# Pairing rate products with half of the out-gate products on TensorE, and moving a residual's square sums and the conditioning columns between engines and panels

**Profiler page.** The page is one execution under the profiler, slowest core; times in us unless marked ns, Lnnn a source line. Parts: engine busy times, 40 slices in busy tenths (PEclk is TensorE's granted clock), DMA queues, the critical chain, the costliest instruction groups (busy, mean ns, idle before and its releaser), DMA issues.

```text
span 1350.5 us, 20607 instructions
## 1 busy us (share of the span) xinstructions
PE 1338.2 (99%) x8808; PEld 1094.4 (81%) x8808; DVE 846.9 (63%) x1139; ACT 489.5 (36%) x767; POOL 138.2 (10%) x153
## 2 busy tenths in 40 slices
PE   9999999999999999999999999999999999999998
PEld 6588988987888888898788888888888787888886
DVE  7377757755467556574665764656666346786654
ACT  6343153042253343444421322313353234344323
POOL 1023114130020110002100000000002111000000
PEclk9999999999999999999999999999999999999999
DMA  5121011023222333122355542222222423122262
GB/s 194 47 78 48 20 48 63 20 95 140 94 94 94 114 124 122 63 94 94 140 188 187 187 157 108 101 93 95 94 94 88 131 101 119 70 81 76 94 172 94
DMA packets 42988, 138.96 MB, mean 103 GB/s; under 512 B 4857, under 2 KB 8569, under 8 KB 42768
## 3 DMA queue, kind: packets, MB, share of 16 engines
q1 hardware_dynamic: 33984, 114.57, 24.7%
q0 software_dynamic: 4864, 17.47, 3.6%
q10 hardware_dynamic: 4048, 5.59, 1.2%
HBM read 131.85 MB, written 2.10 MB: 99 GB/s over the span
## 4 chain that ended last, share of the span: by engine, by line
PE 94%; DVE 2%; DMA 2%; ACT 1%; issue 1%; ACTq 0%; DVEq 0%
PE bank L494 92%; PE bank L497 2%; DMA w_raw<-panels 1%; DVE w_lo L1613 1%; DMA xT<-x 1%; DVE tmp L1613 0%; ACT w_hi L1007 0%; DVE opA_lo L1621 0%; ACT scores L1007 0%; ACT opB_hi L1007 0%; DVE scores L1613 0%; DVE tmp L1621 0%; DVE P L1784 0%; ACT opA_hi L1007 0%; DVE x_tokens L1621 0%
## 5 line engine op out<-in xcount | busy, mean ns | idle before, releaser
L1613 DVE TENSOR_TENSOR w_lo<-w_raw,w_hi 128x1024 fp32r<-128x1024 f32 (+1 forms) x209 | 262.2, 1254 | 330.2 <-ACT w_hi L1007 329.7
L494 PE MATMUL bank<-opA_hi,w_hi 128*128 128x512 f32 x984 | 396.2, 403 | 4.0 <-DVE opA_lo L1621 1.7
L494 PE MATMUL bank<-opA_hi,w_lo 128*128 128x512 f32 x984 | 389.1, 395 | 0.0
L494 PE MATMUL bank<-opA_lo,w_hi 128*128 128x512 f32 x984 | 387.8, 395 | 0.0
L1007 ACT ACTIVATE w_hi<-w_raw 128x1024 fp32r<-128x1024 f32 (+1 forms) x209 | 220.2, 1054 | 351.8 <-DMA w_raw<-panels 351.4
L494 PEld LDWEIGHTS bank<-opA_hi,w_hi 128*128 128x128 f32 x984 | 184.9, 188 | 56.4 <-issue 7.6
L494 PEld LDWEIGHTS bank<-opA_hi,w_lo 128*128 128x128 f32 x984 | 184.9, 188 | 44.7
L494 PEld LDWEIGHTS bank<-opA_lo,w_hi 128*128 128x128 f32 x984 | 185.0, 188 | 43.4 <-issue 1.7
L494 PE MATMUL bank<-opB_hi,w_hi 128*128 128x512 f32 x464 | 184.8, 398 | 0.3 <-DVE w_lo L1613 0.3
L494 PE MATMUL bank<-opB_hi,w_lo 128*128 128x512 f32 x464 | 183.5, 395 | 0.0
L494 PE MATMUL bank<-opB_lo,w_hi 128*128 128x512 f32 x464 | 183.5, 395 | 0.0
(11 more groups left out here) (342 smaller groups left out, 1644.8 us busy)
## 6 DMA issues: line engine op xcount, KB each, us to landing
w_raw<-panels SPq DMA_DIRECT2D x208, 512.0 KB, 3.2
ada_w<-ada POOLq DMA_DIRECT2D x24, 512.0 KB, 4.3
xT<-x ACTq DMA_DIRECT2D x1, 2048.0 KB, 12.3
x_tokens<-x_blocks SPq DMA_DIRECT2D x16, 128.0 KB, 3.7
out<-x_tokens SPq DMA_DIRECT2D x8, 256.0 KB, 2.0
memT<-mem ACTq DMA_DIRECT2D x1, 1024.0 KB, 5.6
w_again<-panels POOLq DMA_DIRECT2D x2, 512.0 KB, 4.9
rotated_q<-P POOLq DMA_DIRECT2D x4, 256.0 KB, 5.3
```

The source lines that it names most:

```text
L494: return pe.matmul(o, lhsT, rhs, start=start, stop=stop, skip_group_check=True)
L1613: return ve.tensor_tensor(o, a, b, op)
```

**Timings so far.**

- median of 3 runs: 1352.01 us (1351.76 to 1354.49)
- profiled execution, its own time: 1351.76 us
- its span in the trace: 1350.5 us
- TensorE matmuls busy: 1338.2 us (99%)
- TensorE weight loads busy: 1094.4 us (81%)
- VectorE busy: 846.9 us (63%)
- ScalarE busy: 489.5 us (36%)
- GpSimd busy: 138.2 us (10%)
- mean granted TensorE clock: 0.999

**Task.**

```python
# first block, rwkv7_branch
a = jax.nn.sigmoid(a0 + ad @ w_lora_a)        # "rate": ad is 64 wide, 512 channels out
g = jax.nn.sigmoid(gd) @ w_lora_g             # "out gate": gd is 160 wide, 512 channels out
...
# end of the first block
hm = rms_norm(x, norm_mlp[i])
x = x + jnp.square(jax.nn.relu(hm @ w_up[i])) @ w_down[i]
return rms_norm(x, norm_final)
...
# second block
c_act = jax.nn.silu(c)
ada = (c_act @ w_ada[l] + b_ada[l])[:, None, :]
shift, scale, gate = jnp.split(ada, 3, axis=-1)
h = _rms(x, g_pre[l]) * (1.0 + scale) + shift
proj = h @ w_in[l]
...
x = x + gate * _rms(y, g_post[l])
```

**Change tried.**

- On TensorE the rate products leave their own two places; each is issued behind the 32-row product of the out gate of the same number, which now opens the accumulation, and the two 128-row products of the group follow. The groups stand eight steps apart instead of four.
- ScalarE and VectorE follow the new order of the results.
- The sums of the squares of the last residual in `down3` are added by GpSimd instead of VectorE, and TensorE reduces them six steps instead of five into the next panel.
- TensorE turns the conditioning sums before `down3` instead of before `down2`; VectorE makes the conditioning columns and the shift rows in `down3`, and GpSimd loads `w_again` there.
- ScalarE makes the exponentials of both decays of the next pair together.
- The store of `gate2` is issued earlier.

```diff
--- before.py
+++ after.py
@@ -121,7 +121,7 @@
 F2_MAX, F2_SOFTMAX, F2_OUT = 8, 10, 3
 F2_GATING, F2_SIGMOID = 6, 7
 UNSCALED, AT_ONCE = 2, 2
-F3_SUMS, F3_SPREAD, F3_WEIGHTS = 5, 3, 1
+F3_SUMS, F3_SPREAD, F3_WEIGHTS = 6, 3, 1
 TOKEN_BANKS = ((4, 5), (6, 7), *((j, 2 + j) for j in (FIRST["out2"] % 2, 1 - FIRST["out2"] % 2)))
 V2_BANK = 3
 F2_LAST = 16 * KT - 2 - 4 * (F2_MAX + F2_SOFTMAX + F2_OUT)
@@ -481,6 +481,9 @@
             return X_PRODUCTS * pair + 2 * LANES * n + lane + 1
         return X_PRODUCTS * pair + 2 * LANES * n + 2 * lane + turned + 1
 
+    def rates_before(f):
+        return FT + f + 2 * (f // 2)
+
     def columns_before(f):
         return f + f // LANES
 
@@ -581,15 +584,17 @@
             mm(bank[2 + t % 2][:, :], th[:, t * NP:(t + 1) * NP], lw[:, :]).then_inc(lora_mm, 1)
 
         def rate(f):
-            if f >= 2:
-                pe.wait_ge(a_done, f - 1)
             mm(bank[4 + f % 2][:, :], la[64:128, f * NP:(f + 1) * NP], P[64:128, 12, :]).then_inc(lora_mm, 1)
 
-        def out_gate(f):
-            if f >= 2:
-                pe.wait_ge(g_done, f - 1)
-            mm(bank[6 + f % 2][:, :], lg[0][:, f * NP:(f + 1) * NP], P[:, 13, :], True, False)
-            mm(bank[6 + f % 2][:, :], lg[1][:, f * NP:(f + 1) * NP], P[0:32, 14, :], False, True).then_inc(lora_mm, 1)
+        def out_gates_and_rates(fs):
+            for f in fs:
+                if f >= 2:
+                    pe.wait_ge(g_done, f - 1)
+                    pe.wait_ge(a_done, f - 1)
+                mm(bank[6 + f % 2][:, :], lg[1][:, f * NP:(f + 1) * NP], P[0:32, 14, :], True, False)
+                rate(f)
+            for f in fs:
+                mm(bank[6 + f % 2][:, :], lg[0][:, f * NP:(f + 1) * NP], P[:, 13, :], False, True).then_inc(lora_mm, 1)
 
         def decay_sums(f):
             if f >= 2:
@@ -607,21 +612,13 @@
         decay(2)
         decay(3)
         p.steps(4)
-        rate(0)
-        rate(1)
-        p.steps(4)
-        rate(2)
-        rate(3)
-        p.steps(4)
         pe.wait_ge(lora_act, 3)
         for j in range(2):
             pe.wait_ge(left[j], 2)
-        out_gate(0)
-        out_gate(1)
-        p.steps(4)
-        out_gate(2)
-        out_gate(3)
-        p.steps(4)
+        out_gates_and_rates((0, 1))
+        p.steps(8)
+        out_gates_and_rates((2, 3))
+        p.steps(8)
         pe.wait_ge(sg_done, FT)
         decay_sums(0)
         decay_sums(1)
@@ -869,7 +866,7 @@
         pe.wait_ge(summed, 2 * KT)
         mean(acc, S)
         p.leave()
-        p.to("down2")
+        p.to("down3")
         pe.wait_ge(ada_step, ADA_PARTS)
         for c in range(3 * KT):
             ins = turn(bank[2 + c // 4][:, c % 4 * NP:(c % 4 + 1) * NP], ada_sum[:, c * NP:(c + 1) * NP])
@@ -1144,7 +1141,7 @@
             act(sg[:, t, :], bank[2 + t % 2][:, :], ACT.Sigmoid).then_inc(sg_done, 1)
 
         def rate(f):
-            ac.wait_ge(lora_mm, FT + f + 1)
+            ac.wait_ge(lora_mm, rates_before(f) + 1)
             act(aa[:, f, :], bank[4 + f % 2][:, :], ACT.Sigmoid, bias=vec("a0", f)).then_inc(a_done, 1)
 
         decay(0)
@@ -1159,10 +1156,10 @@
         p.steps(4)
         rate(0)
         rate(1)
-        p.steps(4)
+        p.steps(8)
         rate(2)
         rate(3)
-        p.steps(16)
+        p.steps(12)
 
         def keys(f):
             n_ = f % LANES
@@ -1241,11 +1238,10 @@
             p.steps(F_TAIL)
             head_root(pair_cols, columns_before(LANES * pair + LANES))
             if fs[-1] + 1 < FT:
-                decays(fs[0] + LANES)
+                for f in fs:
+                    decays(f + LANES)
+                act(root_ready, mat("mean")[:, 0:1], ACT.Sqrt)
             p.steps(F_TAIL2)
-            if fs[-1] + 1 < FT:
-                decays(fs[1] + LANES)
-                act(root_ready, mat("mean")[:, 0:1], ACT.Sqrt)
             for n_, f in enumerate(fs):
                 ac.wait_ge(y6_done, f + 1)
                 act(y[f][:, :], y[f][:, :], ACT.Identity, scale=vec("ln_x_w", f), bias=vec("ln_x_b", f)).then_inc(y7_done, 1)
@@ -1459,6 +1455,11 @@
             if 0 <= i - ADA_LOAD < ADA_PARTS:
                 gp.wait_ge(multiplied, i + 1)
                 ada_load(i - ADA_LOAD)
+            if name == "down3":
+                if m == 0:
+                    gp.wait_ge(cleared, CLEAR["x3_gained"])
+                accumulate(acc[:, :], sq[j][:, :], (squared, 3 * KT + 2 * m + 1), summed, 1 + 2 * KT + m)
+                accumulate(acc2[:, :], tmp[j][:, :], (squared, 3 * KT + 2 * m + 2), summed2, 1 + m)
 
         p = Panels(lambda i: None, lambda i, k: None, end)
 
@@ -1537,12 +1538,11 @@
         gp.memset(acc[:, :], 0.0).then_inc(cleared, 1)
         gp.wait_ge(op_lo, OPERAND["mlp"])
         p.leave()
-        p.to("up3")
+        p.to("down3")
+        gp.memset(acc2[:, :], 0.0).then_inc(cleared, 1)
         gp.wait_ge(ada_step, ADA_PARTS)
         for n in range(UNSCALED):
             load(lora_in_s, w_again[n][:, :, :].rearrange("p k n -> p (k n)"), panels[FIRST["qkv"] + n, :, :])
-        p.to("down3")
-        gp.memset(acc2[:, :], 0.0).then_inc(cleared, 1)
         p.to("ub")
         gp.wait_ge(ada_cols, 10 + 2 * UNSCALED + 1)
         for n in range(UNSCALED):
@@ -1557,6 +1557,8 @@
             for d, s in ((slice(a, b), slice(b, c)), (slice(b, c), slice(a, b))):
                 load(halves_here, rot_k[d, :], P[s, K2, :])
                 load(halves_here, rot_q[d, :, :], P[s, Q2:Q2 + 4, :])
+        gp.wait_ge(ada_cols, 9)
+        load(lora_in_s, gate_line.rearrange("(p k) -> p k", k=KT), gate2)
         p.to("vb")
         p.multiply()
         for n in range(2):
@@ -1573,8 +1575,6 @@
         p.multiply()
         rope(0, kd[0][:, NP:], K2)
         rope(1, P[:, Q2, :], Q2)
-        gp.wait_ge(ada_cols, 9)
-        load(lora_in_s, gate_line.rearrange("(p k) -> p k", k=KT), gate2)
         gp.wait_ge(rope_done, 1)
         for a, b in (HH, HH[::-1]):
             load(lora_in_s, kd[1][b[0]:b[1], NP:], kd[0][a[0]:a[1], NP:])
@@ -1653,15 +1653,6 @@
         def low_gained(op, m, src, gain, n):
             ve.wait_ge(op_hi, n)
             stt(op[1][:, m, :], src, gain, op[0][:, m, :].bitcast(F32), ALU.mult, ALU.subtract).then_inc(op_lo, 1)
-
-        def x3_summed(m):
-            if m == 0:
-                ve.wait_ge(cleared, CLEAR["x3_gained"])
-            j = (FIRST["down3"] + m) % 2
-            for to, part, sums, n in ((acc, sq[j], summed, 2 * KT + m), (acc2, tmp[j], summed2, m)):
-                ve.wait_ge(squared, 3 * KT + 2 * m + (to is acc2) + 1)
-                ve.wait_ge(sums, n)
-                tt(to[:, :], to[:, :], part[:, :], ALU.add).then_inc(sums, 1)
 
         def normed(i):
             j = i % 2
@@ -1764,10 +1755,6 @@
                 tt(xT[:, m, :], ps, xT[:, m, :], ALU.add).then_inc(left[j], 1)
                 if name == "down3":
                     ve.wait_ge(left[j], left_after(i))
-                    if m:
-                        x3_summed(m - 1)
-                    if m == KT - 1:
-                        x3_summed(m)
                     low_gained(opB, m, xT[:, m, :], gain3[:, m:m + 1], OPERAND["x3"] + m + 1)
             elif name == "qkv" and m < UNSCALED:
                 ve.wait_ge(heads_hi, parts_after(N_PANELS - 1) + 1)
@@ -1838,10 +1825,10 @@
         ve.wait_ge(rw_done, 2)
         normed(3)
         p.past(RW_ALONE)
-        p.steps(16)
+        p.steps(8)
 
         def out_gate(f):
-            ve.wait_ge(lora_mm, 2 * FT + f + 1)
+            ve.wait_ge(lora_mm, rates_before(f) + 2 + 1)
             ve.tensor_copy(gg[:, f, :], bank[6 + f % 2][:, :]).then_inc(g_done, 1)
 
         def decay_sums(f):
@@ -2104,16 +2091,6 @@
             ve.wait_ge(angle_step, n + 1)
             ts(dst[:, :], dst[:, :], -3.1415925, ALU.max).then_inc(angle_step, 1)
 
-        for b in range(6):
-            ve.wait_ge(ada_mm, b + 1)
-            ve.reduce_sum(adac[:, 4 * b:4 * b + 4], bank[2 + b][:, :].rearrange("p (c j) -> p c j", c=4), AX.X).then_inc(ada_cols, 1)
-        ve.wait_ge(ada_cols, 6)
-        tt(adac[:, :], adac[:, :], vecs[:, COL["b_ada"]:COL["b_ada"] + 24], ALU.add).then_inc(ada_cols, 1)
-        ve.wait_ge(ada_cols, 7)
-        stt(gain2, adac[:, 8:16], 1.0, vecs[:, COL["g_pre"]:COL["g_pre"] + 8], ALU.add, ALU.mult).then_inc(ada_cols, 1)
-        tt(gate2, adac[:, 16:24], vecs[:, COL["g_post"]:COL["g_post"] + 8], ALU.mult).then_inc(ada_cols, 1)
-        ve.wait_ge(ada_cols, 9)
-        tt(gain3, gain2, vecs[:, COL["norm_final"]:COL["norm_final"] + 8], ALU.mult).then_inc(ada_cols, 1)
         p.steps(2 * KT)
         p.multiply()
         ve.wait_ge(pos_here, 16)
@@ -2128,21 +2105,28 @@
         p.multiply()
         angle(cosT, 0.25, 10)
         p.leave()
-        p.to("up3")
-        p.multiply()
+        p.to("down3")
+        for b in range(6):
+            ve.wait_ge(ada_mm, b + 1)
```

(14 more changed lines are left out.)

**After the run.** The kernel now needs 0.78% more time.

The kernel after takes 1363.73 us (median of 4 runs, 1361.63 to 1366.83) against 1353.25 us for the kernel before beside it (1351.76 to 1355.91). The ratio is 1.0078, 95% interval 1.0049 to 1.0105: slower by 0.5% to 1.05%. The profiled execution took 1364.56 us and its span is 1363.2 us, 12.7 us longer than the span before.

The account below looks back on a forecast made before the run. The prediction took the kernel to be bound by TensorE. Its terms were 1352.0 us before, less 4.0 for the pairing, plus 0.4 for the late sums, giving 1348.4 us, range 1347.0 to 1350.8.

Parts of the forecast that it names:

- the late sums: End of `down3`: square sums moved to GpSimd end about 1 us later, token sums one step later; charged 0.4 us.
- the conditioning work: Work moved into `down3`: claimed to meet slack, with no time charged for it.
- the paired products: Rate and out-gate groups: pairs run side by side, both rate groups vanish, saving about 2 x 2.0 = 4.0 us.
- TensorE bounds: Whole kernel: TensorE instructions cover 1338.2 of 1350.5 us; moved work of other engines pays only where it ends a TensorE wait.
- each product's two instructions go out back to back: Paired groups: only one instruction overlaps, 5 slots where 4 would do; saving some 3.1 us, giving 1349.3 us.
- Nothing is lost where the pairs fail: Paired groups: implied only; no separate charge was stated for pairs that do not overlap.
- The reordered decay exponentials: ScalarE's exponentials of both decays in a new order: taken as nothing.
- The strongest way to a slower kernel: No 32-row/64-row overlap, and late GpSimd sums hold block two's first panels 2 us and more: 1354.8 us; chance of slower 0.03.

**Why the prediction was wrong.**

The forecast was a gain of 3.6 us; the kernel became 0.78% slower (10.5 us between the medians). Two steps of the forecast failed: the late sums were charged 0.4 us and the conditioning work was said to meet slack, which together cost 8.2 us in the profiled execution; and the paired products, forecast to save 4.0 us, saved nothing.

**The main cause is the seam at the end of the first block**: the moved square sums and the moved conditioning work together. These two parts alone, without the rest of the change, made the kernel 0.67% slower (0.52% to 0.83%). Neither does it alone: the sums on GpSimd alone cost 0.07% (-0.03% to 0.17%), the conditioning work in `down3` alone 0.10% (0.01% to 0.19%). ("Seam" is the last MLP segment of the first block, `down3`, with the start of the next block. There VectorE, panel by panel, makes the low part of the next weights, here called the split, and then adds TensorE's finished bank to the residual, here called the eviction.) The mechanism has three links, each measured.

1. The conditioning work puts 1.2 + 1.9 us of VectorE work between a split and the eviction behind it in two panels, so VectorE falls behind TensorE. With this work alone TensorE waited 0.7 us for evictions; in the kernel after, where the splits are longer too, it waited 1.96 us.
2. A late VectorE could catch up: with the conditioning work moved and both adds on VectorE itself it evicts every 4.70 us, and TensorE takes 5.6 us for a panel. But with two adds on GpSimd, that engine is still adding when the next split starts, and the split takes 2.23 us instead of 1.23 us. The loop from eviction over ScalarE's operand, squares and high part to the split and the next eviction becomes 5.71 us, more than TensorE's panel. The lag stays until the end of the segment. With the sums on GpSimd and no conditioning work the spacing was 5.71 us as well, but there was no lag to keep: VectorE ended the segment about 1 us late instead of 7 us, and TensorE did not wait.
3. The last tile is then evicted late, GpSimd's two adds follow it, and TensorE waits 3.0 us for the sums; behind this wait the granted clock is 0.5 for some microseconds. With one of the two adds back on VectorE and all else left, splits took 1.23 us, evictions came at 4.70 us, the wait for the sums vanished and the loss fell to 0.09% (-0.02% to 0.21%).

The Trainium skill, page "SBUF — State Buffer", section "Who interferes with whom", says that a VectorE instruction with two inputs in SBUF contends with a GpSimd instruction that reads SBUF, and that the port pair they share is an exclusive lock. The trace agrees in the main: a split that started 0.14 us after an add took 1.00 us longer, and ended 1.09 us after the add did, a little sooner than a split of 1.23 us begun only then would have.

Step by step:

- *TensorE bounds, and moved work of other engines pays only where it ends a wait of TensorE.* Right. It is busy 99% before and after.
- *A 32-row and a 64-row product on other partitions run side by side, as two 64-row products do; both rate groups vanish, 4.0 us.* Wrong: this is the step that took away the forecast gain. (It did not decide the sign: by the two experiments, 5.9 us gained with pairs that overlap and 9.3 us lost at the seam, the kernel would still have been some 3 us slower, an estimate.) The evidence was of two products with 64 rows each, and I carried it over to unequal ones. In the kernel after they follow each other at 1.05 us. With the short product widened to 64 rows, the added 32 rows zeros, the pairs start 0.01 us apart and the kernel is 0.43% faster than before (0.28% to 0.59%). So the gain was there to be had (4.9 us by the trace, 5.9 us between the medians, 4.0 us forecast), and its condition was missed. The forecast was also low because a whole group became shorter than an out-gate group had been, 3.3 us against 4.1 us. The Trainium skill, page "TensorEngine Tiling (Array Packing)", section "Key Properties", has the rule: changing the tiling mode, not just the tile, drains TensorE. The two timelines agree with it: the pairs with equal rows overlap, those with 32 and 64 rows do not.
- *If each product's two instructions go out back to back, one of them still overlaps: 1349.3 us.* Wrong as well: with unequal rows the two instructions of each product did follow each other, and none overlapped with its neighbour; with equal rows all did.
- *Nothing is lost where the pairs fail.* This was implied, and only half right. The products that do not overlap fill TensorE with few rows for 4.2 us in each group, and in the profiled kernel after the granted clock then falls to 0.5; this made the stretch 3.0 us longer. With the pairing alone the profiled execution kept its clock and was even there, and ten runs gave 0.11% more time (-0.02% to 0.24%).
- *The late sums cost 0.4 us.* Wrong, and with the next step the one that made the kernel slower: the seam cost 8.2 us by the trace, and 9.3 us with its two moves alone. I added the 1.42 us adds behind a punctual eviction, and neither asked what they do to VectorE's split nor whether the eviction would still be punctual.
- *The conditioning work meets slack.* Nearly right for this part alone (0.10%), wrong beside the adds: the slack per panel, 0.9 us, was less than the collision took (1.0 us).
- *The reordered decay exponentials cost nothing.* Doubtful. In the trace after, a wait of TensorE of 1.2 us for an eviction by VectorE stands at 198.4 us, where before there is none, and the landmarks part by 1.4 us there; ScalarE makes the high part of a panel at 187.9 us, behind the exponentials of both decays, where before it made one at 181.8 us between them. That this order is the cause is argued and was not run alone; but in the traces of the pairing alone and of the two moves of the seam alone, which have the old order, the wait is not there. The pairing (0.11%) and the seam (0.67%) already add up to the 0.78%, so in the median its share is within the uncertainty.
- *The strongest way to a slower kernel: no overlap, and late sums that hold TensorE by 2 us and more, 1354.8 us.* The two events did happen. A slower kernel got a chance of 0.03, and the lag that the sums inherit from a VectorE that cannot catch up was not in the price.

**What to carry to other kernels.**

Seen overlap of small matmuls is evidence only for the same numbers of rows: two products on different partitions ran together with 64 rows each, and not with 32 and 64; padding the shorter with zero rows made a pairing that gained nothing worth 0.43%. Before moving work onto GpSimd, look at what VectorE does in the same microseconds, and before bunching work on VectorE compute the loop from one eviction to the next: a loop a little longer than TensorE's panel (5.71 against 5.60 us here) costs almost nothing while VectorE is on time, but it never wins back a lag, so two moves that are each nearly free can be dear together.

**What the runs showed of the hardware.**

- A split of 128x1024 with both inputs in SBUF took up to 2.24 us while GpSimd added two tiles, against 1.23 us alone. In the kernel after and with the sums alone on GpSimd the split ended 1.08 to 1.09 us after the add, wherever in the add it had started. The adds under which the splits started took 1.28 to 1.31 us, and one that met no split 1.29 us.
- fp32 products of 32 and of 64 rows on separate partitions, 512 columns each, followed one another at 1.05 us, two instructions to a product; with 64 rows each the two products of a pair ran at once, and the next instruction of both came 0.43 us later (43.39 and 43.82 us).
- The granted clock fell (0.66 in the stretch from 46.0 to 47.5 us, then 0.54) while TensorE was busy without a gap, 1.50 of 1.50 us, after a run of 32-row and 64-row products. With the pairing alone the same sequence of products kept it at 1.00 in the profiled execution.
